# PSUM banks given out anew, and the order of work around them, in the attention of a four-layer decoder trunk

## The chip, the cores and the metric

The kernel runs on 8 cores of one Trainium2 chip, one sequence of the batch on each core, with no exchange between them. The metric is device time of the slowest core in microseconds (us). Each core has a matrix engine (TensorE, PE in the profile, its weight loads as PEld), a vector engine (VectorE, DVE), a scalar engine (ScalarE, ACT), GpSimd (POOL) and a sync engine (SP). The matrix engine writes its results into PSUM, eight banks of 512 fp32 columns on 128 partitions; ACT and DVE read them from there.

## What is computed

```python
for layer in range(DEPTH):                       # 4 layers, x is (8, 2048, 1024)
    h = rmsnorm(x, g_norm[layer])
    proj = h @ w_in[layer]
    a_u, a_v, a_gate, q, k, v, b_gate, gate_logits = jnp.split(proj, splits, axis=-1)
    y_a = chunked_spatial_gating(jax.nn.gelu(a_u), jax.nn.gelu(a_v), ...) * jax.nn.silu(a_gate)
    y_b = dilated_attention(q, k, v) * jax.nn.silu(b_gate)
    g_a, g_b = jnp.split(jax.nn.sigmoid(gate_logits), N_BRANCHES, axis=-1)
    merged = g_a * (y_a @ w_proj_a[layer]) + g_b * (y_b @ w_proj_b[layer])
    x = x + merged @ w_out[layer]
return rmsnorm(x, g_final)
```

The attention has 16 heads of 64 channels. Each query looks at three sets of keys: the last 128 positions, every 4th of the last 512, every 16th of the last 2048, with a penalty by distance. The three results are combined by their softmax denominators, which is one softmax over all keys, each counted as often as sets hold it.

## The kernel before

Every engine has its own program, written out by hand, and the engines meet only at semaphores. Each engine works strictly in its own order. The layer's stages follow one another: values of all positions (`v_rows`), attention, the rest of the gate projection, two gated merges, the spatial gating, the output projection. Only the attention is touched by the change.

**Attention.** Heads are taken in pairs (`hp`, 8 a layer), one head on partitions 0 to 63 and one on 64 to 127. A pair is cut into 17 tasks (`TASKS`, line 22; `task_of`), in four blocks `b` of 512 queries that begin at tasks 0, 3, 7 and 12 (`FIRST`). The kinds of the tasks in a block are: two "near" (512 score columns a head), then in block 0 one "start" (256), in blocks 1 to 3 two "middle" (384 each), and in blocks 2 and 3 one "far" (512). Task t goes through four steps:

- `scores(t)` (S) on PE: small matmuls with 64 rows, one of each head side by side, into two neighbouring PSUM banks, `bank` and `bank + 1`.
- `weights(t)` (W) on ACT: the exponential of both banks, to SBUF (`PT`, six buffers). Its end frees the two banks.
- `mask(t)` (M) on DVE: multiplies by a table.
- `values(t)` (V) on PE: matmuls with 128 rows that add into the block's two output banks, one for each head. The value tile carries columns of ones, so that the denominators come out beside the outputs.

When a block's last `values` is through, `normalise(n)` (N; n is 4 hp + b) follows: on ACT two logarithms of the denominators and one exponential, on DVE two products (one for each head), each of which frees one output bank. Output banks count through banks 5, 6 and 7 (line 360). `distances` (D) make the next pair's tables, one instruction on ACT and one on DVE for each head.

Between these, PE projects q and k of the next pair, eight groups of eight 512-column matmuls (`next_group(hp + 1, g)`, G0 to G7; even ones q, odd ones k, for block g // 2). DVE copies each out of PSUM (lines 911 and 914). All eight go to bank 4. In the last pair they are groups of the gate projection instead (`next_gate`, copied at line 962). Score tasks go in turn to banks 0, 1 and banks 2, 3.

What PE must wait for is set by `begin` (line 218): the next user of a bank waits until the last user's result has been read. `projected` waits until q and k of the block have been copied.

The order on PE within a pair, with t left out: G0, S2 S3, G1, S4 S5, V0 V1, G2, V2, S6 S7, G3, S8, V3 V4 V5, S9 S10, V6, G4, S11 S12, G5, V7 V8 V9, S13 S14, V10 V11, G6, S15 S16, G7, V12, S17 S18, V13 V14 V15 V16. S17 and S18 are the first two tasks of the next pair; so are W17, W18 and M17 on the other engines.

SP loads the next pair's value tiles from memory (`load_near`, `load_middle`, `load_far`) once blocks of this pair are through.

Of the kernel before, what the change touches and what calls it, by code (L numbers as in the profile page):

```python
# [21 lines left out]
TASKS = 17  # L22
NPT = 6
FIRST = (0, 3, 7, 12)
TABLE = 576
SLOPES = [2.0 ** (-8.0 * (h + 1) / NH) for h in range(NH)]

# [188 lines left out]
def tensor_program(eng, m, ps, sem, v, n_chunks):  # L216
    state = dict(chunk=0)

    def begin(key, *banks):

        for need in sorted({v.last[b] for b in banks if v.last[b]}):
            eng.wait_ge(sem["evac"][need[0]], need[1])
        v.uses[banks[0]] += 1
        v.bank[key] = banks[0]
        v.evac[key] = v.uses[banks[0]]
        for b in banks:
            v.last[b] = (banks[0], v.uses[banks[0]])
# [68 lines left out]
    for l in range(NL):  # L296
# [3 lines left out]
        def qk(hp, w, s, bank):  # L300
            if hp % 2 == 0 and w == 0 and s == 0:
                qk_w[hp // 2] = (acquire(), acquire())
            project(("qk", l, hp, w, s), bank, qk_w[hp // 2][w], (hp % 2) * 128, s)
# [13 lines left out]
            k = ("qk", l, hp, w, s)  # L317
            eng.wait_ge(sem["evac"][v.bank[k]], v.evac[k])

        def scores(t):  # L320
            if t >= 8 * TASKS:
                return
            hp, b, kind, a = task_of(t)
            bank = 2 * (t % 2)
            if kind == "near" and a == 0:
                projected(hp, 0, b)
                projected(hp, 1, b)
            begin(("s", l, t), bank, bank + 1)
            kt = m.KT[hp % 2]
            block = m.QT[hp % 2][:, 512 * b:512 * (b + 1)]  # L330
            if kind == "near":
                for u, c, keys, _ in near_pieces(b, a):
                    ins = both(bank, c, 128, kt[:, keys], near_queries(block, a + u), 16)
            elif kind == "far":
                for x in range(8):
                    ins = both(bank, x * 64, 64, kt[:, x:1024:8], far_queries(block, x), 2)
            else:
                for r, c, n, keys, _ in (middle_pieces(b, a) if b else start_pieces()):
                    ins = both(bank, c, n, kt[:, keys], middle_queries(block, r, n), 4)
            end(("s", l, t), ins)  # L340
# [10 lines left out]
        def values(t):  # L351
            if not 0 <= t < 8 * TASKS:
                return
            hp, b, kind, a = task_of(t)
            n = hp * 4 + b
            loads = 16 * (l * 8 + hp + 1)
            if kind == "near" and a == 0:
                eng.wait_ge(sem["vl0"][b], loads)
                for hh in range(2):
                    begin(("o", l, n, hh), 5 + (2 * n + hh) % 3)  # L360
            if kind in ("start", "middle") and a == 0:
                eng.wait_ge(sem["vl1"][b], loads)
            if kind == "far" and b == 2:
                eng.wait_ge(sem["vl2"], loads)
            eng.wait_ge(sem["masked"], l * 8 * TASKS + t + 1)
            for hh in range(2):
                block = ps[5 + (2 * n + hh) % 3]
                pt = m.PT[t % NPT][:, hh, :]
                if kind == "near":
                    for u, c, _, tile in near_pieces(b, a):  # L370
                        ins = product(n, hh, m.VL0[:, tile, :], pt[:, c:c + 128].rearrange("p (r m) -> p r m", r=16),
                                      near_queries(block, a + u))
                elif kind == "far":
                    for x in range(8):
                        ins = product(n, hh, m.VL2[:, x, :], pt[:, x * 64:x * 64 + 64].rearrange("p (e m) -> p e m", e=2),
                                      far_queries(block, x))
                else:
                    for r, c, w, _, tile in (middle_pieces(b, a) if b else start_pieces()):
                        ins = product(n, hh, m.VL1[:, tile, :], pt[:, c:c + w].rearrange("p (k m) -> p k m", k=4),
                                      middle_queries(block, r, w))  # L380
            end(("pv", l, t), ins)
            for hh in range(2):
                v.done["o", l, n, hh] = v.groups
            v.done["oall", l, hp] = v.groups
            v.done["block", l, n] = v.groups

        gate_w = []

        def next_gate(e):

            f2, s = e // 4, e % 4
            if e == 0:
                gate_w.append(acquire())
            project(("bg", l, f2, s), 4, gate_w[0], f2 * 128, s)
            if e == EARLY - 1:
                release()

        def next_group(hp, g):

            if hp == 8:  # L400
                next_gate(g)
                return
            qk(hp, g % 2, g // 2, 4)
            if g == 7 and hp % 2 == 1:
                release(2)

        scores(0)
        scores(1)
        for hp in range(8):
            t = hp * TASKS  # L410
            next_group(hp + 1, 0)
            scores(t + 2)
            scores(t + 3)
            next_group(hp + 1, 1)
            scores(t + 4)
            scores(t + 5)
            values(t)
            values(t + 1)
            next_group(hp + 1, 2)
            values(t + 2)  # L420
            scores(t + 6)
            scores(t + 7)
            next_group(hp + 1, 3)
            scores(t + 8)
            values(t + 3)
            values(t + 4)
            values(t + 5)
            scores(t + 9)
            scores(t + 10)
            values(t + 6)  # L430
            next_group(hp + 1, 4)
            scores(t + 11)
            scores(t + 12)
            next_group(hp + 1, 5)
            values(t + 7)
            values(t + 8)
            values(t + 9)
            scores(t + 13)
            scores(t + 14)
            values(t + 10)  # L440
            values(t + 11)
            next_group(hp + 1, 6)
            scores(t + 15)
            scores(t + 16)
            next_group(hp + 1, 7)
            values(t + 12)
            scores(t + 17)
            scores(t + 18)
            values(t + 13)
            values(t + 14)  # L450
            values(t + 15)
            values(t + 16)

# [139 lines left out]
def scalar_program(eng, m, ps, ps2, sem, v):  # L593
# [63 lines left out]
    for l in range(NL):  # L657
# [43 lines left out]
        for hp in range(8):  # L701
            t, n = hp * TASKS, 4 * hp
            weights(t + 2)
            weights(t + 3)
            weights(t + 4)
            weights(t + 5)
            normalise(n)
            weights(t + 6)
            weights(t + 7)
            weights(t + 8)  # L710
            distances(hp + 1, 0)
            weights(t + 9)
            weights(t + 10)
            normalise(n + 1)
            weights(t + 11)
            weights(t + 12)
            distances(hp + 1, 1)
            weights(t + 13)
            weights(t + 14)
            normalise(n + 2)  # L720
            weights(t + 15)
            weights(t + 16)
            weights(t + 17)
            weights(t + 18)
            normalise(n + 3)
# [41 lines left out]
        for n in range(32):  # L767
# [6 lines left out]
            bank = result(key)  # L774
# [58 lines left out]
def vector_program(eng, m, ps, sem, v):  # L833
# [72 lines left out]
    for l in range(NL):  # L906
# [61 lines left out]
        for hp in range(8):  # L968
            t, n = hp * TASKS, 4 * hp
            mask(t + 1)  # L970
            next_group(hp + 1, 0)
            normalise(n - 1, 0)
            mask(t + 2)
            normalise(n - 1, 1)
            mask(t + 3)
            next_group(hp + 1, 1)
            mask(t + 4)
            mask(t + 5)
            next_group(hp + 1, 2)
            normalise(n, 0)  # L980
            normalise(n, 1)
            mask(t + 6)
            next_group(hp + 1, 3)
            mask(t + 7)
            mask(t + 8)
            distances(hp + 1, 0)
            mask(t + 9)
            mask(t + 10)
            next_group(hp + 1, 4)
            normalise(n + 1, 0)  # L990
            normalise(n + 1, 1)
            mask(t + 11)
            mask(t + 12)
            next_group(hp + 1, 5)
            distances(hp + 1, 1)
            mask(t + 13)
            mask(t + 14)
            next_group(hp + 1, 6)
            normalise(n + 2, 0)
            normalise(n + 2, 1)  # L1000
            mask(t + 15)
            mask(t + 16)
            next_group(hp + 1, 7)
            mask(t + 17)
        normalise(31, 0)
        normalise(31, 1)
# [332 lines left out]
```

## Time and profile before

| | |
|---|---|
| median of 3 runs | 3703.55 us |
| lowest and highest run | 3271.02 and 3795.16 us |
| the profiled execution | 3269.35 us |
| its slowest core, first to last instruction | 3267.7 us |
| PE busy | 97% |
| ACT, DVE busy | 45%, 53% |

The profile is of one execution, taken on the slowest core. Busy time counts engine instructions only. Matmuls are pipelined and their ends are modelled, so that a matmul is drawn longer than the spacing of two. "L595" is line 595 of the kernel; since the kernel's helpers record the instructions, one line stands for many (L235 every matmul, L595 most of ACT, L835 most of DVE).

### The profile page before, as it was taken

Reading aid. Unit: us, or ns where it says so; the run is one execution under the profiler, and the core shown is the slowest. Engines: PE = TensorE matmul, PEld = TensorE weight load, DVE = VectorE, ACT = ScalarE, POOL = GpSimd, SP = SyncE. Lnnn points to the kernel's source line nnn. Section 1 sums busy time; section 2 is a strip of 40 time slices with the busy share of each in tenths; the row PEclk is TensorE's granted clock in tenths of the full one; section 3 lists DMA queues with packets and bytes.
Section 4 is the critical chain, followed back from the end, with each engine's and each line's share of the span. In section 5 each row is a group of like instructions: output and inputs, shape, how many; then the busy total and the mean of one; then the engine's idle time right before and its main releaser. Section 6 shows DMA issues by size and latency. Waiting matters only on the chain.

```text
span 3267.7 us, 67106 instructions; the slowest of 8 cores (3258.2 to 3267.7 us)
## 1 busy us (share of the span) xinstructions
PE 3153.7 (97%) x24608; PEld 1789.4 (55%) x24608; DVE 1717.6 (53%) x2781; ACT 1467.2 (45%) x2317; POOL 183.2 (6%) x214
## 2 busy tenths in 40 slices
PE   6999999999999999999999999999999999999998
PEld 4556447444756644744475554564447655465443
DVE  4578414643567722564357772256354776226635
ACT  3488416322268732632227872353132886244213
POOL 0000000000000000000100000000010000000000
PEclk9999999999999999999999999999999999999999
DMA  7644223324553432222454432233245443332225
GB/s 184 115 87 94 52 39 40 40 34 56 109 105 80 88 57 37 39 32 39 59 122 93 99 79 39 40 40 40 37 61 134 85 92 81 39 40 34 33 39 142
DMA packets 414540, 224.92 MB, mean 69 GB/s; under 512 B 174736, under 2 KB 404496, under 8 KB 414224
## 3 DMA queue, kind: packets, MB, share of 16 engines
q0 software_dynamic: 216608, 109.36, 26.5%
q1 hardware_dynamic: 197616, 111.26, 12.1%
q8 instruction: 208, 3.41, 0.4%
q14 instruction: 108, 0.88, 0.1%
HBM read 296.37 MB, written 33.55 MB: 101 GB/s over the span
## 4 chain that ended last, share of the span: by engine, by line
PE 86%; DVE 6%; issue 4%; ACT 3%; DMA 1%; ACTq 0%; DVEq 0%; POOL 0%; SPq 0%; POOLq 0%
PE ps L235 86%; ACT arena L595 3%; DVE arena L835 2%; DVE arena L911 2%; DVE arena L861 1%; DMA arena<-w_in 1%; DMA arena<-x 0%; DVE arena L914 0%; DVE arena L962 0%; ACTq L599 0%; DVEq L839 0%; POOL arena L1165 0%; ACTq L676 0%; DVEq L1281 0%; DVE arena L844 0%
## 5 line engine op out<-in xcount | busy, mean ns | idle before, releaser
L235 PE MATMUL ps<-arena 128*128 128x512 bf16 (+5 forms) x24608 | 3153.7, 293 | 101.8 <-ACT arena L595 48.9
L235 PEld LDWEIGHTS ps<-arena 128*128 128x128 bf16 (+1 forms) x24608 | 1789.4, 101 | 1465.8 <-issue 220.9
L595 ACT ACTIVATE arena<-ps 128x512 bf16<-128x512 f32 (+4 forms) x1600 | 1093.7, 705 | 1513.2 <-PE ps L235 1464.5
L835 DVE TENSOR_TENSOR arena<-ps,arena 128x512 bf16<-128x512 f32 (+2 forms) x768 | 518.6, 688 | 810.8 <-PE ps L235 711.4
L835 DVE TENSOR_TENSOR arena<-arena 128x1024 bf16<-128x1024 bf16 (+4 forms) x1000 | 575.3, 591 | 310.1 <-ACT arena L595 286.2
L595 ACT ACTIVATE arena<-arena 128x512 bf16<-128x512 f32 (+2 forms) x432 | 261.8, 628 | 170.9 <-DVE arena L835 126.6
L1165 POOL DMA_DIRECT2D arena<-w_in x144 | 126.1, 878 | 1987.2 <-PE ps L235 1986.2
L835 DVE TENSOR_TENSOR ps<-ps,arena 128x512 f32<-128x512 f32 x128 | 79.8, 692 | 129.4 <-PE ps L235 129.4
L911 DVE CAST arena<-ps 128x512 bf16<-128x512 f32 x128 | 88.3, 690 | 70.3 <-PE ps L235 70.3
L861 DVE SCALAR_TENSOR_TENSOR arena<-arena 128x512 bf16<-128x512 f32 (+1 forms) x160 | 108.0, 745 | 5.3 <-ACT arena L595 5.3
L879 DVE CAST arena<-ps 128x512 bf16<-128x512 f32 x64 | 43.9, 687 | 113.6 <-PE ps L235 110.0
L914 DVE CAST arena<-ps 128x512 bf16<-128x512 f32 x128 | 88.6, 692 | 25.9 <-PE ps L235 22.5
L1072 DVE SCALAR_TENSOR_TENSOR arena<-arena 128x512 bf16<-128x512 bf16 x128 | 88.6, 692 | 14.1 <-DVE arena L1067 0.9
L1067 DVE SCALAR_TENSOR_TENSOR arena<-arena,ps 128x512 bf16<-128x512 bf16 x128 | 87.1, 680 | 0.0
L777 ACT ACTIVATE arena<-arena 128x512 bf16<-128x512 f32 x128 | 80.6, 629 | 12.0 <-ACT arena L595 0.4
L595 ACT ACT_TABLE_LOAD x29 | 37.2, 1283 | 95.6 <-DVE arena L835 33.8
L1165 POOL DMA_DIRECT2D arena<-w_o x32 | 28.0, 876 | 300.4 <-PE ps L235 300.4
L844 DVE TENSOR_SCALAR arena<-ps 128x512 f32<-128x512 f32 x20 | 13.8, 691 | 49.9 <-PE ps L235 49.9
L1165 POOL DMA_DIRECT2D arena<-w_pa x16 | 14.0, 874 | 382.4 <-PE ps L235 382.4
L1165 POOL DMA_DIRECT2D arena<-w_pb x16 | 14.0, 873 | 367.0 <-PE ps L235 367.0
L1058 DVE TENSOR_SCALAR arena<-arena 128x1024 bf16<-128x1024 bf16 x64 | 25.7, 482 | 8.3 <-ACT arena L595 8.3
L962 DVE COPY arena<-ps 128x512 f32<-128x512 f32 x32 | 22.1, 692 | 7.5 <-PE ps L235 6.5
(11 smaller groups left out, 34.1 us busy)
## 6 DMA issues: line engine op xcount, KB each, us to landing
arena<-w_in POOLq DMA_DIRECT2D x144, 512.0 KB, 7.1
arena<-vd SPq DMA_DIRECT2D x256, 192.0 KB, 4.2
vd<-arena SPq DMA_DIRECT2D x128, 192.0 KB, 2.0
arena<-w_o POOLq DMA_DIRECT2D x32, 512.0 KB, 6.8
arena<-vd SPq DMA_DIRECT2D x32, 384.0 KB, 6.0
arena<-x SPq DMA_DIRECT2D x8, 1024.0 KB, 12.4
arena<-w_pb POOLq DMA_DIRECT2D x16, 512.0 KB, 5.9
arena<-w_pa POOLq DMA_DIRECT2D x16, 512.0 KB, 5.9
```

Of the source, the lines that this page charges most:

```text
L235: return eng.matmul(out, lhsT=lhsT, rhs=rhs, start=start, stop=stop, skip_group_check=True)
L595: return eng.activation(out=out, in_=in_, func=func, scale=scale)
L777: eng.activation(out=m.JUNK, in_=gg, func=AF.Square, scale=1.0, accum_out=m.SSQ[:, hb, i:i + 1]).then_inc(sem["ssq"], 1)
L835: return eng.tensor_tensor(out=out, in0=a, in1=b, op=op)
L861: eng.scalar_tensor_tensor(out=out, in0=x, scalar=g, in1=m.RSTD[s], op0=ALU.mult, op1=ALU.mult).then_inc(sem["ht"], 1)
L879: eng.tensor_copy(out=m.VST[n % 6].rearrange("p a (h c) -> p a h c", h=3)[:, :, 0:3:2, :], in_=ps[bank][:, :].rearrange("p (a h c) -> p a ...
L911: eng.tensor_copy(out=m.QT[hp % 2][:, s * 512:(s + 1) * 512].rearrange("p (r m) -> p r m", r=16), in_=ps[bank].rearrange("p (m r) -> p r m ...
L914: eng.tensor_copy(out=m.KT[hp % 2][:, s * 512:(s + 1) * 512], in_=ps[bank]).then_inc(sem["evac"][bank], 1)
L1058: eng.tensor_scalar(out=m.VN[:, :, c, :], in0=m.VN[:, :, c, :], scalar1=m.SSQ[:, 0, c:c + 1], scalar2=None, op0=ALU.mult).then_inc(sem["vn ...
L1067: eng.scalar_tensor_tensor(out=sg, in0=sg, scalar=1.0, in1=ps[bank][:, :], op0=ALU.add, op1=ALU.mult).then_inc(sem["evac"][bank], 1)
L1072: eng.scalar_tensor_tensor(out=uu, in0=uu, scalar=0.5, in1=sg, op0=ALU.mult, op1=ALU.mult).then_inc(sem["ug"], 1)
L1165: eng.dma_start(out=m.W[i % NSLOT], in_=w.rearrange("(kt p) f -> p kt f", p=128)).then_inc(sem["w"][i % NSLOT], 16)
```

## The change

Each score task, each projection group and each block of outputs is given its own bank number, and the order on PE, ACT and DVE is rewritten for it. No instruction is added or left out.

- Outputs of blocks 0, 1, 2, 3 lie in banks 4 5, 6 7, 0 1, 2 3.
- Scores, by the first of their two banks: S2 4, S3 6, S4 4, S5 6, S6 6, S7 0, S8 4, S9 0, S10 6, S11 0, S12 4, S13 6, S14 4, S15 6, S16 2, S17 4, S18 6.
- Groups G0 to G7: banks 0, 1, 3, 3, 3, 2, 3, 4.
- PE order: G0, S2 S3, G1, S4 S5, G2, V0, S6 S7, V1 V2, G3, V3 V4 V5 V6, G4, S8 S9, G5, S10 S11 S12, G6, V7, S13 S14, V8 V9 V10, S15 S16, V11, G7, V12 V13 V14, S17 S18, V15 V16.
- ACT order: W2 to W7, N(n), D0, N(n+1), W8 to W14, D1, W15 W16, N(n+2), W17 W18, N(n+3).
- DVE order: M1, G0, N(n-1) first half, M2, N(n-1) second half, M3, G1, M4 M5, G2, M6 M7, G3, N(n), D0, G4, N(n+1), M8 M9, G5, M10 M11, G6, M12 M13 M14, D1, M15 M16, G7, N(n+2), M17.

```diff
+OUT = (4, 6, 0, 2)
...
-        def scores(t):
+        def scores(t, bank):
...
-            bank = 2 * (t % 2)
...
-                    begin(("o", l, n, hh), 5 + (2 * n + hh) % 3)
+                    begin(("o", l, n, hh), OUT[b] + hh)
...
-                block = ps[5 + (2 * n + hh) % 3]
+                block = ps[OUT[b] + hh]
...
-        scores(0)
-        scores(1)
+        scores(0, 4)
+        scores(1, 6)
         for hp in range(8):
             t = hp * TASKS
-            next_group(hp + 1, 0)
-            scores(t + 2)
-            scores(t + 3)
-            next_group(hp + 1, 1)
-            scores(t + 4)
-            scores(t + 5)
+            next_group(hp + 1, 0, 0)
+            scores(t + 2, 4)
+            scores(t + 3, 6)
+            next_group(hp + 1, 1, 1)
+            scores(t + 4, 4)
+            scores(t + 5, 6)
+            next_group(hp + 1, 2, 3)
             values(t)
+            scores(t + 6, 6)
+            scores(t + 7, 0)
             values(t + 1)
-            next_group(hp + 1, 2)
             values(t + 2)
-            scores(t + 6)
-            scores(t + 7)
-            next_group(hp + 1, 3)
-            scores(t + 8)
+            next_group(hp + 1, 3, 3)
             values(t + 3)
             values(t + 4)
             values(t + 5)
-            scores(t + 9)
-            scores(t + 10)
             values(t + 6)
-            next_group(hp + 1, 4)
-            scores(t + 11)
-            scores(t + 12)
-            next_group(hp + 1, 5)
+            next_group(hp + 1, 4, 3)
+            scores(t + 8, 4)
+            scores(t + 9, 0)
+            next_group(hp + 1, 5, 2)
+            scores(t + 10, 6)
+            scores(t + 11, 0)
+            scores(t + 12, 4)
+            next_group(hp + 1, 6, 3)
             values(t + 7)
...
```

## Rows read from the trace of the kernel before

**Rows 1.** The page: busy time of the engines, and the chain by engine.

```profile
PE 3153.7 (97%) x24608; PEld 1789.4 (55%) x24608; DVE 1717.6 (53%) x2781; ACT 1467.2 (45%) x2317; POOL 183.2 (6%) x214
...
PE 86%; DVE 6%; issue 4%; ACT 3%; DMA 1%; ACTq 0%; DVEq 0%; POOL 0%; SPq 0%; POOLq 0%
```

**Rows 2.** Stretches of two pairs: us, busy PE, PEld, DVE, ACT, POOL, clock, DMA.

```profile
289.86:318.08 28.22, 26.73 (x371) 16.92 (x367) 22.25 (x36) 22.78 (x32) 1.75 (x2) 1.00 0.30 72
...
992.40:1020.60 28.20, 26.70 (x364) 16.88 (x365) 22.25 (x35) 22.76 (x32) 1.76 (x2) 1.00 0.59 109
```

**Rows 3.** Timeline of one pair, PE (start, duration, what, idle before).

```profile
292.70 5.76 PE L235 MATMUL ps<-arena 128*128 128x512 bf16 x70 [0.47 <-DVE arena L911]
298.64 1.89 PE L235 MATMUL ps<-arena 128*128 128x512 bf16 x8 [0.19 <-DVE arena L911]
300.90 5.32 PE L235 MATMUL ps<-arena 64*128 64x128 bf16 x88 [0.37 <-ACT arena L595]
306.50 11.74 PE L235 MATMUL ps<-arena 128*128 128x512 bf16 x174 [0.29 <-DVE arena L911]
```

**Rows 4.** Timeline, PE, short stretches, each asked by itself.

```profile
312.39 0.38 PE L235 MATMUL ps<-arena 128*128 128x512 bf16 x1
...
312.70 0.25 PE L235 MATMUL ps<-arena 64*128 64x128 bf16 x2
...
309.79 0.34 PE L235 MATMUL ps<-arena 64*128 64x128 bf16 x8
...
310.06 0.26 PE L235 MATMUL ps<-arena 128*128 128x128 bf16 x2
...
308.28 1.00 PE L235 MATMUL ps<-arena 128*128 128x128 bf16 x15
...
310.44 0.60 PE L235 MATMUL ps<-arena 128*128 128x64 bf16 x15
...
312.90 0.66 PE L235 MATMUL ps<-arena 64*128 64x64 bf16 x15
...
313.71 0.38 PE L235 MATMUL ps<-arena 128*128 128x512 bf16 x1
...
300.90 0.40 PE L235 MATMUL ps<-arena 64*128 64x128 bf16 x8 [0.37 <-ACT arena L595]
...
301.34 0.22 PE L235 MATMUL ps<-arena 128*128 128x128 bf16 x1
...
315.98 0.34 PE L235 MATMUL ps<-arena 64*128 64x128 bf16 x6
```

**Rows 5.** Timeline of the same pair, ACT.

```profile
295.07 1.73 ACT L595 ACTIVATE arena<-ps 128x1024 bf16<-128x1024 f32 x2 [1.40 <-PE ps L235]
298.14 1.19 ACT L595 ACTIVATE arena<-ps 64x512 f32<-64x512 f32 x2 [1.35 <-PE ps L235]
...
299.96 0.79 ACT L595 ACTIVATE arena<-ps 128x768 bf16<-128x768 f32 x1
...
306.55 1.92 ACT L595 ACTIVATE arena<-ps 128x1024 bf16<-128x1024 f32 x2
308.36 0.69 ACT L595 ACTIVATE arena<-arena 128x576 f32<-128x576 f16 x1
...
316.48 1.94 ACT L595 ACTIVATE arena<-ps 128x1024 bf16<-128x1024 f32 x2 [1.09 <-PE ps L235]
```

**Rows 6.** Timeline of the same pair, DVE.

```profile
291.86 0.69 DVE L911 CAST arena<-ps 128x512 bf16<-128x512 f32 x1 [0.87 <-PE ps L235]
...
296.20 1.26 DVE L835 TENSOR_TENSOR arena<-arena 128x1024 bf16<-128x1024 bf16 x2 [0.55 <-ACT arena L595]
...
300.23 1.41 DVE L835 TENSOR_TENSOR arena<-ps,arena 64x512 bf16<-64x512 f32 x2 [1.73 <-ACT arena L595]
301.67 0.56 DVE L835 TENSOR_TENSOR arena<-arena 128x768 bf16<-128x768 bf16 x1
```

**Rows 7.** Timeline, the start of the attention in layer 0.

```profile
123.45 1.02 PE L235 MATMUL ps<-arena 128*128 128x512 bf16 x4 [1.49 <-DVE arena L911]
```

More of the change, by code:

```diff
@@ L387, in tensor_program, with next_gate @@
         gate_w = []
-        def next_gate(e):
+        def next_gate(e, bank):
             f2, s = e // 4, e % 4
@@ L393, in next_gate, with next_group @@
                 gate_w.append(acquire())
-            project(("bg", l, f2, s), 4, gate_w[0], f2 * 128, s)
+            project(("bg", l, f2, s), bank, gate_w[0], f2 * 128, s)
             if e == EARLY - 1:
                 release()
-        def next_group(hp, g):
+        def next_group(hp, g, bank):
             if hp == 8:
-                next_gate(g)
+                next_gate(g, bank)
                 return
-            qk(hp, g % 2, g // 2, 4)
+            qk(hp, g % 2, g // 2, bank)
             if g == 7 and hp % 2 == 1:
                 release(2)
-        scores(0)
-        scores(1)
+        scores(0, 4)
+        scores(1, 6)
         for hp in range(8):
             t = hp * TASKS
-            next_group(hp + 1, 0)
-            scores(t + 2)
-            scores(t + 3)
-            next_group(hp + 1, 1)
-            scores(t + 4)
-            scores(t + 5)
+            next_group(hp + 1, 0, 0)
[5 more added lines that the diff above has]
+            next_group(hp + 1, 2, 3)
             values(t)
+            scores(t + 6, 6)
+            scores(t + 7, 0)
             values(t + 1)
-            next_group(hp + 1, 2)
             values(t + 2)
-            scores(t + 6)
-            scores(t + 7)
-            next_group(hp + 1, 3)
-            scores(t + 8)
+            next_group(hp + 1, 3, 3)
             values(t + 3)
@@ L427, in tensor_program @@
             values(t + 5)
-            scores(t + 9)
-            scores(t + 10)
             values(t + 6)
-            next_group(hp + 1, 4)
-            scores(t + 11)
-            scores(t + 12)
-            next_group(hp + 1, 5)
+            next_group(hp + 1, 4, 3)
[6 more added lines that the diff above has]
+            next_group(hp + 1, 6, 3)
             values(t + 7)
+            scores(t + 13, 6)
+            scores(t + 14, 4)
             values(t + 8)
             values(t + 9)
-            scores(t + 13)
-            scores(t + 14)
             values(t + 10)
+            scores(t + 15, 6)
+            scores(t + 16, 2)
             values(t + 11)
[L442 to L445, printed above, removed]
+            next_group(hp + 1, 7, 4)
             values(t + 12)
-            scores(t + 17)
-            scores(t + 18)
             values(t + 13)
             values(t + 14)
+            scores(t + 17, 4)
+            scores(t + 18, 6)
             values(t + 15)
@@ L706, in scalar_program @@
             weights(t + 5)
-            normalise(n)
             weights(t + 6)
             weights(t + 7)
+            normalise(n)
+            distances(hp + 1, 0)
+            normalise(n + 1)
             weights(t + 8)
-            distances(hp + 1, 0)
             weights(t + 9)
             weights(t + 10)
-            normalise(n + 1)
             weights(t + 11)
             weights(t + 12)
-            distances(hp + 1, 1)
             weights(t + 13)
             weights(t + 14)
-            normalise(n + 2)
+            distances(hp + 1, 1)
             weights(t + 15)
             weights(t + 16)
+            normalise(n + 2)
             weights(t + 17)
@@ L979, in vector_program @@
             next_group(hp + 1, 2)
+            mask(t + 6)
+            mask(t + 7)
+            next_group(hp + 1, 3)
             normalise(n, 0)
             normalise(n, 1)
[L982 to L985, printed above, removed]
             distances(hp + 1, 0)
-            mask(t + 9)
-            mask(t + 10)
             next_group(hp + 1, 4)
@@ L991, in vector_program @@
             normalise(n + 1, 1)
+            mask(t + 8)
+            mask(t + 9)
+            next_group(hp + 1, 5)
+            mask(t + 10)
             mask(t + 11)
+            next_group(hp + 1, 6)
             mask(t + 12)
-            next_group(hp + 1, 5)
-            distances(hp + 1, 1)
             mask(t + 13)
             mask(t + 14)
-            next_group(hp + 1, 6)
-            normalise(n + 2, 0)
-            normalise(n + 2, 1)
+            distances(hp + 1, 1)
             mask(t + 15)
@@ L1003, in vector_program @@
             next_group(hp + 1, 7)
+            normalise(n + 2, 0)
+            normalise(n + 2, 1)
             mask(t + 17)
```

## The prediction

> **What bounds the kernel now.** I read the page first: the matrix engine (PE) is busy for 97% of the span and the chain that ended last is PE for 86% [rows 1]. The reader is to see that only PE's time counts, and that little of it is idle. Then the table of stretches for a head pair in layer 0 and one in layer 1: each takes 28.2 us, PE is shown busy for 26.7 of them, ACT for 22.8, DVE for 22.25, the clock granted in full [rows 2]. There are 8 pairs in each of 4 layers, 32 pairs, so a tenth of a microsecond in a pair is 3.2 us in the kernel. The change touches only this stage.
>
> "Busy" is modelled: a 512-column matmul is drawn 0.38 us long while eight of them take 1.89 us from first start to last end, one per (1.89-0.38)/7 = 0.216 us [rows 3]. So I read starts, in the PE timeline of one pair and in short stretches of it [rows 3, 4]. Spacings: projection group 8 x 0.216 = 1.73; value product on 128 columns (1.00-0.22)/14 = 0.056, on 64 columns (0.60-0.19)/14 = 0.029; far scores (0.66-0.22) over 8 concurrent couples = 0.46, a couple 0.055. Hence in us: values near 0.45 (block 0's first 0.34), middle and block 0's start 0.34 and 0.23, far 0.47; scores near 0.22, middle 0.21, start 0.16, far 0.46.
>
> A **visit** is a run of score tasks (64 rows) between work on 128 rows. Entering costs: last 512-column matmul at 312.39, first score at 312.70, 0.31 instead of 0.216, so 0.095. Leaving: the last couple of the visit at 309.79 starts about 0.19 before its end 310.13, the next product at 310.06, 0.12 instead of 0.03, so 0.09 [rows 4]. A visit costs 0.19; there are nine in a pair.
>
> Without a wait the next matmul starts 0.07 before the modelled end of the last (312.77 and 312.70). So a stall is the idle shown plus 0.07 [rows 3, 4]: G1 (292.70) 0.47+0.07 = 0.54; G3 (298.64) 0.26; S8 (300.90) 0.44; V3 (301.34, after an end at 301.30) 0.11; G5 (306.50) 0.36; G7 (313.71, after 313.56) 0.22. Sum 1.93. The releasers are DVE's casts of the group before, because every group shares bank 4, and once ACT at S8, which waits for W6 [rows 3]. Delivered without stalls this pair would take 28.22-1.93 = 26.29. That is the ceiling: 1.93 x 32 = 62 us plus the visits.
>
> **The change part by part.** *Nine visits to eight* (S8 joins S9): -0.19, if nothing else moves. No instruction is added or removed on any engine; DMAs and their waits are the same, and none of PE's waits in a pair is for a DMA [rows 3]. The value tiles of the next pair are loaded after blocks 1, 2 and 3; their first users follow by over 4 us in either order. Semaphore waits change place, and cost nothing where the engine has work queued.
>
> *Banks.* A group no longer waits for its predecessor's cast, save G3 and G4 (bank 3). In exchange score tasks and groups wait for normalisations, and S17 for G7's cast. I walk one pair, with lags read from the rows: score end to its weights (W) on ACT 316.32 to 316.48, 0.16, which I use, within 0.05, for every reader of PE's results; weights end to mask (M) 0.10 (295.07+1.02 = 296.09, the mask at 296.20); cast end to PE 292.55 to 292.70, weights end to PE 300.75 to 300.90, 0.15 both [rows 4 to 6]. ACT spacing: near and far weights 1.92-1.02 = 0.90, middle 0.79 less the same overlap of 0.11, start about 0.5 by its fewer elements (an estimate), a normalise 298.14 to 299.96, 1.82; DVE starts on its result 2.09 after its start (300.23); tables (D) 0.69 [rows 5, 6]. DVE: 0.71 each for casts, wide masks and normalise halves, 0.56 a middle mask [rows 6].
>
> PE starts with no waits, zero at G0: S2 S3 1.82; G1 2.27; S4 S5 4.09; G2 4.60; V0 6.32; S6 S7 6.76; V1 V2 7.26; G3 7.94; V3 to V6 9.66; G4 11.24; S8 S9 13.06; G5 13.56; S10 to S12 15.38; G6 16.37; V7 18.10; S13 S14 18.64; V8 to V10 19.14; S15 S16 20.37; V11 21.14; G7 21.61; V12 to V14 23.33; S17 S18 24.66; V15 V16 25.16; end 25.97. (This sum is 0.1 below 26.29-0.19; I keep 0.1 open for rounding.)
>
> Now ACT and DVE against it. The last normalise of the pair before starts on ACT at about 1.0 (W17, W18 and a normalise are ahead of it), is ready at 2.92 (DVE 3.09); W2 2.83 to 3.43, W3 3.32 to 4.34. *S5* (banks 6, 7) needs W3: 4.49 against 4.33, **stall 0.16**. DVE: normalise n-1 first half 3.09, M2, second half 4.24 to 4.94; *G2* (bank 3) needs it: 5.09 against 4.76, **0.33**. M4, M5, then G2's cast 7.69 to 8.38; *G3* (bank 3): 8.53 against 8.44, **0.09**. V3 opens banks 6, 7, freed by W6 at 8.6: free. N(n) on ACT 9.41 to 11.33, on DVE 11.50 to 12.91; S8 (bank 4) is due at 13.65 with the delays so far: 0.6 to spare. This stall of 0.44 in the old order is gone. N(n+1) ACT 12.2 to 14.12, DVE, behind G4's cast, 14.55 to 15.96; *S10* (bank 6): 16.10 against 15.97, **0.13**. W8 to W12 run from 14.20 to 19.24; S14, S15 and V12 find their banks free by 0.2, 0.0 and 0.05 us. W14, D1, W15, W16 (to 23.86), M16 to 24.65, G7's cast 24.68 to 25.37; *S17* (bank 4): 25.52 against 25.38, **0.14**. The end stands at 26.83; normalise n+2 frees bank 0 for the next G0 0.17 us before it is due, and the state at the start repeats. Stalls 0.85 in place of 1.93. With the 0.1 left open a pair takes 26.9: 28.22-26.9 = 1.32, times 32 = 42 us.
>
> Two terms the trace does not price. After a stalled short group the issue seems late again (V3's 0.11 behind S8's stall [rows 4]). S5, S10 and S17 are such places: between 0 and 3 x 0.11 a pair, 0 to 11 us; I take 3, one such place in each pair. At the start of a layer S1 must wait for the last initial cast (0.16+0.69+0.15 = 1.0 after that group's end, less S0 before it), some 0.8 us; against it G1's stall there, 1.49 shown, goes, as bank 1 is free [rows 7]. Bounds -1 to +1 us a layer; I take zero. At a layer's end the gate groups take banks 0 to 3, while the last two output blocks lie in them: bank 0 is free by then, bank 2 is free 3.4 us after V16 and wanted at 3.45. Zero, bound 2 us in all.
>
> Forecast: 42-3 = 39 us less than the profiled 3269.35 us: **3230 us**. That execution is beside the lowest of the three runs shown, 3271.02; the median shown, 3703.55, is 13% above it. All my times are on the scale of the profiled execution.
>
> **A rule beside the rows.** The rows give 0.095 us for a change between 64 and 128 rows. The Trainium skill, TensorEngine Tiling, Key Properties, says that changing the tiling mode drains the engine. The trace agrees that it costs something, 0.095; if a full drain were the whole modelled tail, 0.38-0.216 = 0.164, a visit would be worth 0.33 and the forecast 3226.
>
> **The rivals.**
> *All stalls go* (3200 to 3214): if W17, W18 and the normalise come earlier than in my walk, S5 and G2 do not wait: 26.0 a pair, 2.2 x 32 = 70, at best 3199. For it: stalls of 0.1 are within my rounding. Against it: G2's 0.33 follows from one ACT queue and a 1.92 us normalise. Chance 0.13.
> *Stalls only change place* (3246 to 3275): the waits at V8, S15, V12 and G0 that I find free by 0.0 to 0.2 us are not, and each stalled visit pays the late issue. Another 0.6 to 1.3 a pair: 3249 to 3271. For it: five near ties. Chance 0.24.
> *The two normalisations in a row hold up ACT* (above 3275): N(n), D0, N(n+1) now stand ahead of W8, 1.82+0.69+1.82 = 4.3 us without a weight. The place is S10, which waits for N(n+1) on DVE and has no slack; all later weights follow. Each 0.1 us by which the pair's ACT queue comes later is 3.2 us. Late by 1.3 the gain is nil; late by 2.0 it is 3291; over 2% slower needs 3.4. For it: ACT needs 22.8 of then 26.9 us. Against it: S13's weights find ACT idle again. Chance 0.08.
> My forecast, 3215 to 3245: 0.55.
>
> **Range and chances.** 3206 to 3264 holds the forecast, most of both neighbours and leaves about 0.2 outside. 2% of 3269 is 65 us (about what a measurement of this kernel can tell from no change): faster means under 3204, at the very ceiling, 0.06; slower means above 3334, 0.03; within, 0.91.
>
> **What would show it.** Right: pairs of 26.9 us in the table of stretches, eight visits; no idle before G1, G5, G7; idle before G2 released by DVE line 835 (the normalise half) of about 0.25, small ones at S5, S10, S17. Wrong: a pair at 26.2 or less (ACT's start state misjudged), or PE idle released by ACT or DVE at S10, V7 or S15 of more than 0.3 (ACT queue late). The forecast also fails if stages outside attention change length.

## The result and the profile after

The changed kernel takes 3235.93 us (median of 4 runs, 3235.77 to 3587.56); the kernel before, measured beside it, has runs from 3267.75 us. The ratio is 0.9899, with a 95% interval of 0.9884 to 0.9915: 1.0% less time. The medians are not to be compared with each other, since single executions of either kernel run up to 16% longer with a lower clock on one or both halves of the chip; the ratios here are of undisturbed executions. The profiled execution took 3235.85 us, against 3269.35 before: 33.5 us less, where 39 were forecast.

The page of the changed kernel, its span, busy times and the chain by engine:

```profile
span 3234.3 us, 67262 instructions; the slowest of 8 cores (3229.1 to 3234.3 us)
PE 3143.7 (97%) x24608; PEld 1789.9 (55%) x24608; DVE 1723.8 (53%) x2781; ACT 1469.4 (45%) x2317; POOL 183.7 (6%) x214
...
PE 83%; ACT 5%; DVE 5%; issue 5%; DMA 1%; DVEq 0%; ACTq 0%; POOL 0%; SPq 0%; POOLq 0%
```

Busy times hardly moved [rows 1]. PE's share of the chain is 3 points lower; ACT's is 2 higher, that of issue 1 higher, DVE's 1 lower.

The table of stretches of the changed kernel, one head pair (us; busy PE, PEld, DVE, ACT, POOL; clock; DMA share; GB/s):

```profile
285.38:312.95 27.57, 26.55 (x371) 16.90 (x368) 22.44 (x36) 22.81 (x32) 1.76 (x2) 1.00 0.29 72
```

A pair takes 27.57 us instead of 28.22 [rows 2]: 0.65 less, not 1.32. Times 32 that is 21 us. The pair is a fair sample: from the first to the last score of a layer, added up over the four layers, the two traces show 890.66 us before and 868.12 after, 22.5 less. The other 11 to 12 us lie elsewhere: in the stretch behind the attention in layer 1, first before, then after.

```profile
1144.30:1356.10 211.80, 209.68 (x1222) 119.31 (x1219) 59.76 (x99) 83.47 (x163) 11.36 (x13) 0.99 0.29 43
...
1148.30:1152.00 3.70, 3.69 (x11) 1.45 (x12) 1.45 (x4) 3.69 (x6) 0.00 (x0) 0.61 0.01 2
```

```profile
1133.50:1341.30 207.80, 207.80 (x1222) 118.95 (x1219) 60.46 (x100) 83.15 (x163) 11.38 (x13) 1.00 0.30 44
```

The same work took 211.8 us before and takes 207.8 now; layers 2 and 3 show the same numbers, layer 0 had no such loss. The PE timeline of the kernel before shows its place:

```profile
1148.31 1.98 PE L235 MATMUL ps<-arena 128*128 128x512 bf16 x6 [2.12 <-DVE arena L835]
```

PE waits 2.12 us for DVE to free an output bank. Then the granted clock is 0.61 over the next 3.7 us, a mean between its two levels of 1.2 and 2.4 GHz and near the lower one, which is most of the other 1.9 us.

Inside a pair, the PE timeline of the changed kernel:

```profile
285.20 5.15 PE L236 MATMUL ps<-arena 128*128 128x64 bf16 x54
290.51 10.89 PE L236 MATMUL ps<-arena 128*128 128x512 bf16 x118 [0.15 <-DVE arena L836]
302.18 11.14 PE L236 MATMUL ps<-arena 64*128 64x128 bf16 x199 [0.78 <-DVE arena L836]
```

The idle of [rows 3] before G1, G3, S8 and G5 is gone. In its place stand 0.15 before G2, as forecast, and 0.78 before S10, where 0.13 was forecast. Both wait for DVE line 836, a normalise product. ACT and DVE of the same pair, from N(n) on:

```profile
296.24 1.21 ACT L596 ACTIVATE arena<-arena 128x512 f32<-128x512 f32 x2
298.54 1.20 ACT L596 ACTIVATE arena<-ps 64x512 f32<-64x512 f32 x2 [1.10 <-DVE arena L836]
299.83 0.63 ACT L596 ACTIVATE arena<-arena 128x512 f32<-128x512 f32 x1
```

```profile
297.04 1.41 DVE L836 TENSOR_TENSOR arena<-ps,arena 64x512 bf16<-64x512 f32 x2 [0.48 <-PE ps L236]
298.48 0.76 DVE L836 TENSOR_TENSOR arena<-arena 128x576 bf16<-128x576 f32 x1
299.27 0.69 DVE L912 CAST arena<-ps 128x512 bf16<-128x512 f32 x1
300.63 1.41 DVE L836 TENSOR_TENSOR arena<-ps,arena 64x512 bf16<-64x512 f32 x2 [0.67 <-ACT arena L596]
302.07 0.69 DVE L836 TENSOR_TENSOR arena<-arena 128x1024 bf16<-128x1024 bf16 x1
```

ACT's first row is the last step of N(n) and the table D0. Then ACT sits idle for 1.10 us, until DVE has done both products of N(n) (297.04+1.41 = 298.45), and starts N(n+1) at 298.54. Both normalisations put the inverse denominators into one buffer, `DD`, and the second may not overwrite it before DVE has read it. N(n+1) is ready at 300.46, DVE's products end at 302.04, S10 starts at 302.18.

### The profile page after: what moved, and what is told of

It reads as the page before. It is cut to its first block, busy times and chain, and to the rows that moved or that the text cites. A ratio compares the mean times of both kernels' runs of the same rounds, so it can differ in the third digit from the quotient of the medians.

```text
span 3234.3 us, 67262 instructions; the slowest of 8 cores (3229.1 to 3234.3 us)
## 1 busy us (share of the span) xinstructions
PE 3143.7 (97%) x24608; PEld 1789.9 (55%) x24608; DVE 1723.8 (53%) x2781; ACT 1469.4 (45%) x2317; POOL 183.7 (6%) x214
## 4 chain that ended last, share of the span: by engine, by line
PE 83%; ACT 5%; DVE 5%; issue 5%; DMA 1%; DVEq 0%; ACTq 0%; POOL 0%; SPq 0%; POOLq 0%
PE ps L236 83%; ACT arena L596 5%; DVE arena L836 3%; DVE arena L862 1%; DMA arena<-w_in 1%; DMA arena<-x 0%; DVE arena L915 0%; DVEq L840 0%; POOL arena L1166 0%; DVEq L948 0%; DVE arena L912 0%; ACTq L693 0%; ACTq L690 0%; ACTq L600 0%; DVEq L1282 0%
## 5 line engine op out<-in xcount | busy, mean ns | idle before, releaser
L836 DVE TENSOR_TENSOR arena<-arena 128x1024 bf16<-128x1024 bf16 (+4 forms) x1000 | 584.3, 592 | 326.9 <-ACT arena L596 299.6
```

The costliest lines, as they stand in the source:

```text
L836: return eng.tensor_tensor(out=out, in0=a, in1=b, op=op)
```

## The experiments

The theory: (a) of the missing 0.67 a pair, most is the single buffer `DD`, through N(n+1) and S10; (b) the 12 us nobody forecast are the bank alternation at the end of layers 1 to 3. The rival to (a) is the one of the prediction, ACT's queue order; the rival to (b) is the new order of the pair's end. One distance serves for all of (a): from the start of G5 to the start of S10. Without a wait it is 1.82 us, as from G0 to S2; in the changed kernel it is 2.69, in the median of 32 pairs. So S10 waits some 0.86 us.

**A second buffer.** `e1_two_dd`, from the changed kernel:

```diff
+        self.DD2 = self.at(r + 37888, [512], F32)
...
+            if n % 4 == 1:
+                dd = m.DD2
+                if n > 4:
+                    k = ("o", l, n - 4, 1)
+                    eng.wait_ge(sem["evac"][v.bank[k]], v.evac[k])
+            else:
+                dd = m.DD
...
-            tt(m.VY[...], ps[bank][r, :], m.DD[r, :], ALU.mult)
+            tt(m.VY[...], ps[bank][r, :], (m.DD2 if n % 4 == 1 else m.DD)[r, :], ALU.mult)
```

> The changed kernel with a second buffer for the inverse denominators, used by block 1's normalise alone. Theory: N(n+1) on ACT waits 1.10 us for DVE to have read N(n)'s buffer, and that makes S10 wait (0.78 us shown, some 0.85 against a start without a wait). With the buffer N(n+1) can start 1.0 earlier (297.54 in place of 298.54 in the pair that begins at 285.38), DVE gets to its second half at 301.40, S10 at 301.55 instead of 302.18: about 0.63 a pair, 20 us in all, near 3216 us, ratio 0.984 to the kernel before. Rival (ACT's queue order, two normalisations and a table in a row, holds S10 up): the buffer changes little, since the ACT work ahead is the same; 3230 to 3236 us.

Measured: 3215.33 us, ratio 0.9837 (0.9819 to 0.9854). Its table of stretches for a pair, and ACT at N(n+1):

```profile
281.04:307.84 26.80, 26.55 (x371) 16.91 (x368) 22.35 (x36) 22.91 (x32) 1.77 (x2) 1.00 0.29 73
```

```profile
291.89 1.20 ACT L597 ACTIVATE arena<-arena 128x512 f32<-128x512 f32 x2
293.20 1.19 ACT L597 ACTIVATE arena<-ps 64x512 f32<-64x512 f32 x2
294.49 0.63 ACT L597 ACTIVATE arena<-arena 128x512 f32<-128x512 f32 x1
```

N(n+1) now begins 0.11 after the table, without a wait for DVE; G5 to S10 takes 1.92 instead of 2.69, and a pair takes 26.80 us. The queue's order is unchanged, so the rival falls; the time is what the buffer theory gave.

**One buffer, guarded by halves.** `e2_half_wait`, from the changed kernel:

```diff
-                k = ("o", l, n - 1, 1)
+                k = ("o", l, n - 1, 0)
                 eng.wait_ge(sem["evac"][v.bank[k]], v.evac[k])
             act(m.DD[0:64, :], ps[oa][64:128, :], AF.Ln)
+            if n:
+                k = ("o", l, n - 1, 1)
+                eng.wait_ge(sem["evac"][v.bank[k]], v.evac[k])
             act(m.DD[64:128, :], ...)
```

> The changed kernel with one buffer, but each half of it guarded by itself: the first logarithm of N waits for the first DVE product of the block before, the second logarithm for the second. Theory of the buffer: the first logarithm starts 0.6 to 0.7 earlier, the second when N(n)'s second product ends; 0.6 a pair, 18 to 20 us, ratio near 0.984. Rival of the queue order: no change from the changed kernel (3236).

Measured: lowest run 3215.68 us, the next 3219.60, ratio 0.9845 (0.9824 to 0.9866), the same as with two buffers within the intervals. Its pair, and ACT's first logarithm of N(n+1):

```profile
275.90:302.90 27.00, 26.60 (x372) 16.93 (x369) 22.49 (x36) 22.83 (x32) 0.00 (x0) 1.00 0.31 75
```

```profile
292.76 0.59 ACT L596 ACTIVATE arena<-ps 64x512 f32<-64x512 f32 x1 [0.37 <-DVE arena L839]
```

Of the 1.10 us of waiting 0.37 is left, now for the first product; G5 to S10 takes 2.07. The rest of the wait was for the second product, which reads the half of the buffer that the first logarithm doesn't touch.

**The table out of the way.** `e3_table_later` moves one call on ACT and one on DVE:

```diff
             normalise(n)
-            distances(hp + 1, 0)
             normalise(n + 1)
+            distances(hp + 1, 0)
```

> The changed kernel with the table work D0 moved behind N(n+1), on ACT and on DVE. If the order of ACT's queue held S10 up, 0.69 us less ahead of N(n+1) would shorten the pair by up to 0.69, 22 us. Theory of the buffer: N(n+1) still waits for DVE's second product of N(n), so S10 comes no sooner: within 3 us of the changed kernel, or a little slower as W8 follows later.

Measured: 3248.92 us, ratio 0.9939 (0.9918 to 0.996); slower than the changed kernel by 13 us, more than I had expected. Its pair, which begins at 289.80, ACT's timeline in it, and PE's:

```profile
289.80:317.70 27.90, 26.66 (x368) 16.92 (x364) 22.13 (x36) 22.81 (x32) 1.75 (x2) 1.00 0.28 70
```

```profile
300.61 0.63 ACT L596 ACTIVATE arena<-arena 128x512 f32<-128x512 f32 x1
302.91 1.20 ACT L596 ACTIVATE arena<-ps 64x512 f32<-64x512 f32 x2 [1.67 <-DVE arena L836]
304.20 1.20 ACT L596 ACTIVATE arena<-arena 128x512 f32<-128x512 f32 x2
```

```profile
306.56 0.37 PE L236 MATMUL ps<-arena 64*128 64x128 bf16 x8 [0.78 <-DVE arena L836]
307.16 9.05 PE L236 MATMUL ps<-arena 64*128 64x64 bf16 x145 [0.23 <-ACT arena L596]
```

N(n+1) starts 13.11 us after the pair's start, in the changed kernel 13.16 (298.54-285.38): taking 0.69 us from the queue ahead of it only lengthens the idle before it, 1.67 for 1.10. S10 waits the same 0.78. The table now stands directly ahead of W8 and W9, and S11, which needs W9's bank, waits: 0.23 us are shown, and from S10 to G6 the median of 32 pairs is 1.44 instead of 1.03. Most of the 13 us come from this; the pair shown is 0.33 longer, which is 11. It also shows where the prediction's slower rival would have begun.

**The bank alternation alone.** `e4_edge_only`, from the kernel before:

```diff
     for l in range(NL):
-
+        bankset[0] = 0
         qk_w = {}
```

> The kernel before, with one line: at the start of each layer the alternation of banks is set back, so that the first gate groups after the attention go to banks 0 to 3 in layers 1 to 3 too, as in layer 0. Theory: the kernel before loses 4.0 us at the end of the attention in each of layers 1 to 3 (2.1 us of waiting for an output bank, the rest at a granted clock of 0.61 behind it); without it 3269 - 12 = 3257 us, ratio 0.9963, and the stretch after the attention takes 207.8 us in every layer. Rival (the 12 us come from the new order at the end of a pair, not from the banks): no change, the stretch stays at 211.8 us.

Measured: 3258.32 us, ratio 0.9968 (0.9956 to 0.998). The stretch behind the attention in layer 1:

```profile
1145.70:1353.60 207.90, 207.08 (x1202) 119.00 (x1217) 59.79 (x99) 83.22 (x163) 11.38 (x13) 1.00 0.30 44
```

The 4 us are gone with nothing else moved. `next_banks` alternates between banks 0 to 3 and 4 to 7 and stands at 4 when layers 1 to 3 begin, at 0 in layer 0. In the kernel before, the last block's outputs lie in banks 7 and 5 (`5 + (2 * n + hh) % 3` with n = 31), which these layers' first gate groups want. In the changed kernel they lie in banks 2 and 3, and 4 to 7 are long free. So (b) holds: about a third of the gain is this (10.5 us by the ratio, 3 x 3.9 = 11.7 by the stretches, of 33.5), and one line gives it without the rest of the change.

**What a visit costs.** `e5_nine_visits`, from the changed kernel:

```diff
             scores(t + 17, 4)
-            scores(t + 18, 6)
             values(t + 15)
+            scores(t + 18, 6)
             values(t + 16)
```

> The changed kernel with V15 between S17 and S18, nine visits of scores in a pair again. No wait is moved: W17 and W18 run on ACT 0.9 us apart, so S18 can come 0.5 later. Theory of the trace's starts: a visit costs 0.095 going in and 0.09 going out, 0.19 a pair, 31 of them a layer-pair count of 32 less the last of each layer, 5.3 us: 3241, ratio 0.9915. Rival (full tail of 0.164 each way): 0.33 a pair, 9 us: 3245, ratio 0.993. Rival (hidden): 3236.

(The extra visits are 28, as the last pair of a layer has no S17 and S18; 28 x 0.19 is the 5.3.)

Measured: 3236.97 us in its fastest run, 3238.10 in the profiled one, ratio 0.9902 (0.9873 to 0.9931). The rival "hidden" came nearest. A pair takes as long as with eight visits, and so do the four layers from first to last score (868.15 us, and 868.12 with eight visits):

```profile
287.52:315.08 27.56, 26.63 (x371) 16.92 (x368) 22.42 (x36) 22.81 (x32) 1.76 (x2) 1.00 0.29 73
```

The starts of S4 and S5, in short stretches, first of the changed kernel, then of this one:

```profile
289.51 0.40 PE L236 MATMUL ps<-arena 64*128 64x128 bf16 x8
...
289.99 0.37 PE L236 MATMUL ps<-arena 64*128 64x128 bf16 x8
```

```profile
291.65 0.40 PE L236 MATMUL ps<-arena 64*128 64x128 bf16 x8
...
291.92 0.37 PE L236 MATMUL ps<-arena 64*128 64x128 bf16 x8
```

S5 waits for W3. It comes 0.48 after S4 in the changed kernel and 0.27 here: the visit's 0.2 was taken out of that wait. Behind S17 the pair hangs on ACT (W17, W18, the normalise, W3), and PE has time to spare. So I put the extra visit ahead of S17, `e8_nine_visits_before_s17`:

```diff
             scores(t + 13, 6)
-            scores(t + 14, 4)
             values(t + 8)
+            scores(t + 14, 4)
             values(t + 9)
```

> The changed kernel with V8 between S13 and S14, so nine visits again, but with the extra one ahead of S17 and not behind it. In e5 the extra visit fell where ACT sets the time: G0 came 0.2 later and S5's wait for W3 was 0.2 shorter, 3237 us in all. Theory: here ACT waits for PE (before W13, W15 and W17), so the visit's 0.19 moves S17, W17, the normalise behind them and the next pair: 0.19 x 32 = 6 us, near 3242, and the distance from the first to the last score of a layer grows from 217.1 to 218.6 us. Rival (a visit costs nothing, the 0.09 on either side are only drawn): 3236. Rival (full tail): 9 us or more, 3245.

Measured: 3240.46 us, ratio 0.9913 (0.9894 to 0.9932).

```profile
283.69:311.39 27.70, 26.32 (x359) 16.94 (x364) 22.51 (x36) 22.78 (x32) 1.77 (x2) 1.00 0.30 72
```

27.70 against 27.57, 0.13 a pair, and 4.5 us in all by the times. From the first to the last score a layer takes 217.8 us in the mean, against 217.0: 3.1 us over the four, where 6 were expected. So a visit on the path costs something, less than the 0.19 that the starts give, and not the 0.33 of a full tail. The two kernels' ratios overlap; the size rests on the pair's stretch and on four runs between 3238.17 and 3241.08. Part of the missing 0.06 can be seen: counted from the start of V7, V11 comes 0.18 later than in the changed kernel and V12 only 0.13 later (medians of 28 pairs). What takes up the 0.05 between them was not tested.

**A better version.** `e6_two_dd_cast_later` adds to e1, on DVE:

```diff
             distances(hp + 1, 0)
-            next_group(hp + 1, 4)
             normalise(n + 1, 0)
             normalise(n + 1, 1)
+            next_group(hp + 1, 4)
```

> The kernel of e1 with G4's cast on DVE moved behind both products of N(n+1). Theory: with the second buffer the chain V6, N(n+1) on ACT, its products on DVE, S10 is held 0.36 us by G4's cast, and S10 still waits 0.2 to 0.3; without the cast it does not wait: 0.2 a pair, 6 us less than e1, near 3209, ratio 0.982. Rival (the wait goes to the cast's user G6 or to masks behind it): the same as e1.

Measured: lowest run 3210.49 us, ratio 0.9822 (0.9802 to 0.9841). A pair:

```profile
282.56:309.27 26.71, 26.48 (x370) 16.87 (x367) 22.16 (x36) 22.91 (x32) 1.75 (x2) 1.00 0.31 76
```

G5 to S10 now takes 1.83, so the cast was the last thing that held S10 up. But in e1 that was 0.10 us a pair and not the 0.2 to 0.3 of the expectation.

`e7_products_together` adds to e6, on DVE:

```diff
             normalise(n - 1, 0)
-            mask(t + 2)
             normalise(n - 1, 1)
+            mask(t + 2)
             mask(t + 3)
```

> The kernel of e6 with both products of N(n-1) ahead of M2 on DVE at the start of a pair. Theory: the wait before G2 (0.15 shown, some 0.2) is for the second product, behind M2's 0.41 us; it goes, and only S5's wait for W3 is left: 0.2 a pair, 6 us less than e6, near 3203, ratio 0.980. Rival (the start of the pair hangs on ACT alone): S5's wait grows or stays, G2 gains under 0.1, 3206 to 3209.

Measured: lowest run 3206.35 us, ratio 0.9811 (0.9788 to 0.9833). A pair, and from its list of waits the rows of ACT and of PE's weight load:

```profile
281.11:307.63 26.52, 26.44 (x370) 16.89 (x367) 22.17 (x36) 22.92 (x32) 1.75 (x2) 1.00 0.31 76
```

```profile
ACT arena L597 <- PE ps L237: 3.2, 6, 1.2
PEld ps L237 <- issue: 2.3, 6, 0.4
```

No wait of PE for ACT or DVE is left in the list, which holds none under 0.15. From S4 to G2 the median is 0.78 instead of 0.99, so G2's wait is gone as the theory said; S5's wait for W3, 0.25 to 0.3, is still there. The time, though, lies in the rival's range of 3206 to 3209. Both steps gave 3 to 4 us where 6 were expected; their intervals overlap, and that e7 beats e6 rests on the pair (26.52 against 26.71) and on the lowest runs, which lie apart (three of e7 from 3206 to 3208, four of e6 from 3210 to 3212). Over 28 pairs, all but the last of each layer, the mean falls by 0.08 only, so the pair shown flatters the step. e7 is faster than both kernels of the change.

## Why the prediction was right or wrong

*The time.* 3230 was forecast, 3235.93 came, inside 3206 to 3264. That it is so near is in part luck, two misses of opposite sign: the pairs gave 21 us, not 42, and 12 us came from a place put at zero. Without those 12 the time would have been about 3248, in the range of the rival "Stalls only change place".

*Nine visits to eight, 0.19 a pair.* Roughly right: an extra visit cost 0.10 to 0.13 a pair on the path (e8) and nothing where ACT sets the time (e5). The prediction counted it in full and did not ask on which side of ACT's slack the saved visit lay.

*The stalls of bank 4.* Right in kind: G1, G3, G5, G7 and S8 no longer wait. S5 (0.48 from S4, without a wait about 0.2) and G2 wait, as forecast; G3 and S17 don't wait by 0.15 us or more, the least that the timeline shows.

*S10, "stall 0.13".* This is the step that failed. The walk let N(n+1) start on ACT at 12.2, when V6 was through; it starts at 13.16. I followed the PSUM banks and left out the other buffer that normalise shares, `DD`, whose wait stands in the code I had read. The walk's own 12.91 for the end of N(n)'s products on DVE would have put it at 13.0. The row shows 0.78 idle, about 0.85 against an unhindered start, so 0.72 a pair and 23 us too little. e1 takes that wait away and wins 21 us, e2 takes most of it away by another means and wins 16 to 20. Idle of more than 0.3 before S10 was among the signs of being wrong that the prediction named. The stalls of a pair are then some 1.3 us (S5 0.25, G2 0.20, S10 0.85), not 0.85.

*The rival that held up ACT.* It had the right place, S10, "which waits for N(n+1)", and the wrong cause: not the queue's order but a wait of its first instruction (e3).

*A layer's end, "Zero".* Wrong. "The gate groups take banks 0 to 3" is true of layer 0 alone. I had the end of layer 0 in view and the pairs of two layers, and did not lay the end of a later layer beside it; 211.8 against 207.9 us stood in the trace. For the same reason the ceiling of 62 us plus the visits was too low.

*The late issue behind short stalled groups, 3 us,* was not tested by itself. The layer's start, put at zero, was not either; in layer 0 the idle there is 0.67 before S1, released by DVE, against the 1.49 before G1 [rows 7], so that S1 waits about as the prediction said.

*What can be told from no change.* I called 2%, 65 us, about what a measurement can tell, and put 0.91 on that. As a class of size it was right, as a statement on the measurement it was wrong: three runs of the changed kernel lie between 3235.77 and 3236.01, and the interval of the ratio is 0.15% wide on either side. The 1.0% is clearly a gain.

*A visit at the full tail, 3226.* That would have changed the forecast by 4 us; e8 measured 0.13 for a visit where the full tail would give 0.33.

## What to carry to other kernels

When an order is rewritten, list for each moved instruction every buffer that it waits for, in SBUF as well as in PSUM: two calls brought side by side here met in a scratch buffer that nobody had needed to double while they were far apart. Look at the edges of a repeated stage in every repetition, since a toggle that is carried over can stand differently each time. And a microsecond saved on an engine counts only where the others wait for it; the same extra visit cost 3 to 4.5 us on one side of ACT's slack and nothing on the other.

## What the runs showed of the hardware

A wait of 2.12 us of PE at the end of the attention was followed by 3.7 us at a granted clock of 0.61, so that it cost about 4.0 us in all; e4, without the wait, has the full clock there. It did not go so every time. The trace of the kernel before has this wait 24 times, in three layers on eight cores, always of 2.12 or 2.13 us. After 21 of them the next 3.7 us ran at 0.54 to 0.66; after three (core 0 in layer 1, core 6 in layers 1 and 3) at 1.00. On cores 0 and 6 in layer 1 the way from this wait to PE's next one of over 0.5 us was 496.57 us, and 498.25 or 498.26 on the six others: the lower clock alone cost 1.7 us. Waits of 0.78 us in the pairs left the clock at 1.00 over the pair, and in the changed kernel one of 1.07 us (layer 1, at 1123.35) was followed by 3.7 us at 1.00.
